# Merge stage in three phases, with four Strassen pairs for the attention gate and GpSimd adding h's two parts

### What does this kernel compute?

```python
b_gla = (rmsnorm(o_gla, g_gla).reshape(B, T, GLA_V) * jax.nn.silu(gr)) @ w_gla_o
...
b_na = o_na.reshape(B, T, NA_W) @ w_na_o
mix = (jax.nn.sigmoid(m_gla) * b_gla + jax.nn.sigmoid(m_na) * b_na) @ w_out
x = x + gt1 * mix
```

### What was edited?

The loop becomes three unrolled phases. First the GLA output's projection for all eight tiles, gated at once by the sigmoid of m_gla. Then m_na for four pairs of tiles by Strassen's seven products, each over a quarter of the channels (k) and half of the tokens. Last the attention output's projection for all eight tiles, and the sum. Strassen needs combinations of blocks of h, and h is only kept as its two parts: GpSimd adds them (`whole`) in the first phase, VectorE forms the three combinations and one rearranged block, ScalarE rounds them and VectorE takes their low parts. GpSimd also makes two of the four weight sums of each pair and most of the low parts. The eight `rest` pieces are spread over the second and third phases.

```diff
-            with pool.Fori(0, NK) as j:
-                lo(1, j * 2 + C_POST + 1)
-                lo(0, j * 2 + C_POST + 2)
...
+            def whole(k):
+                pool.tensor_tensor(hf[:, k:k + 4, :], h_hi[:, k:k + 4, :].bitcast(F32), h_lo[:, k:k + 4, :].bitcast(F32), ALU.add)\
+                    .then_inc(tm_set, 1)
+            lo(C_GO % 2, C_GO + 1)
+            pool.wait_ge(ko_ps, 1)
+            pool.wait_ge(pv_ps, 19)
+            whole(0)
+            lo((C_GO + 1) % 2, C_GO + 2)
+            whole(4)
...
+            for c in range(-1, M_PAIRS):
+                m_unit_low(c, "A12")
+                if c < 0:
+                    lo((C_GO + 2) % 2, C_GO + 3)
+                    m_pooled(0, "S1", "A21", "A22", ALU.add)
+                    lo((C_GO + 3) % 2, C_GO + 4)
+                m_unit_low(c + 1, "A11")
+                if c >= 0:
+                    m_pooled(c + 1, "S1", "A21", "A22", ALU.add)
+                m_unit_low(c + 1, "S1")
+                m_pooled(c + 1, "S3", "A11", "A21", ALU.subtract)
+                m_unit_low(c + 1, "S3")
+                m_unit_low(c + 1, "A22")
+                m_unit_low(c + 1, "S4")
...
-            def merge(at, first=False):
-                if not first:
-                    pe.wait_ge(sn_set, at(1, 0))
-                project(1, at(2, C_POST + 1), hh, hl, PJ, 0, k1=3 if first else NK, stop=not first, done=None if first else mna_ps)
...
+            def half_product(j, w_hi, w_lo, a_hi, a_lo, k0, k1, done):
+                for k in range(k0, k1):
+                    for b in range(2):
+                        out = PJ[:, (j % 2 * 2 + b) * BANK:(j % 2 * 2 + b) * BANK + HALF]
+                        tok = slice(b * HALF, (b + 1) * HALF)
+                        pe.matmul(out, w_hi[:, j % 2 * 4 + k, :], a_hi[:, k, tok], start=k == 0, stop=False)
+                        pe.matmul(out, w_hi[:, j % 2 * 4 + k, :], a_lo[:, k, tok], start=False, stop=False)
+                    for b in range(2):
+                        out = PJ[:, (j % 2 * 2 + b) * BANK:(j % 2 * 2 + b) * BANK + HALF]
+                        tok = slice(b * HALF, (b + 1) * HALF)
+                        mm = pe.matmul(out, w_lo[:, j % 2 * 4 + k, :], a_hi[:, k, tok], start=False, stop=k == 3)
+                if k1 == 4:
+                    mm.then_inc(done, 1)
...
+            for j in range(NK):
+                slot = (C_GO + j // 2) % 2
+                weights = whi[:, slot, :, :], wlo[:, slot, :, :], og_hi, og_lo
+                if j % 2 == 0:
+                    pe.wait_ge(lo_done, C_GO + j // 2 + 1)
+                if j == 0:
+                    pe.wait_ge(og_lod, 3)
+                    half_product(j, *weights, 0, 2, bg_ps)
                     values(19)
-                    project(1, None, hh, hl, PJ, 0, k0=3, start=False, done=mna_ps)
                     pe.wait_ge(og_lod, 4)
-                    pe.wait_ge(pt_cp, 20)
-                if not first:
-                    rest(at, 0)
-                    rest(at, 1)
-                    pe.wait_ge(t1_set, at(1, 0))
-                project(0, at(2, C_POST + 2), lambda k: og_hi[:, k, :], lambda k: og_lo[:, k, :], PJ, 1, k1=4, done=bg_ps)
-                def columns():
-                    pe.wait_ge(ada2_rows, at(1, 1))
-                    pe.matmul(PA[:, 1536:1544].rearrange("p (a c) -> p a c", c=2), rest_rows[:, :],
-                              ident[:, :].rearrange("p (a r) -> p a r", a=4)[:, :, 0:2], start=True, stop=True).then_inc(ada2_ps, 1)
-                def attended(k0, k1):
-                    project(0, None, lambda k: ona_hi[:, k, :], lambda k: ona_lo[:, k, :], PA, 0, k0=k0, k1=k1, w0=4,
-                            start=k0 == 0, stop=k1 == 4, done=bn_ps if k1 == 4 else None)
-                if first:
-                    pe.wait_ge(on_lo, 4)
-                    attended(0, 2)
-                    pe.wait_ge(cond_again, 2)
-                    pe.wait_ge(ko_cp, 1)
-                    rest(at, 0)
-                    rest(at, 1)
-                    attended(2, 4)
-                    columns()
-                else:
-                    pe.wait_ge(ada2_cp, at(1, 0))
-                    columns()
-                    pe.wait_ge(t2_set, at(1, 0))
-                    attended(0, 4)
-            merge(lambda m, c: c, first=True)
-            with pe.Fori(0, NK - 1) as j:
-                merge(lambda m, c: j * m + (m + c))
+                    half_product(j, *weights, 2, 4, bg_ps)
+                else:
+                    if j == 1:
+                        pe.wait_ge(pt_cp, 20)
+                    else:
+                        pe.wait_ge(t1_set, j - 1)
+                    half_product(j, *weights, 0, 4, bg_ps)
...
+            m_near, m_far = slice(0, HALF), slice(HALF, TOK)
+            m_operand = {"P1": (h_hi[:, 0:4, m_near], h_lo[:, 0:4, m_near]), "P2": (h_hi[:, 4:8, m_near], h_lo[:, 4:8, m_near]),
+                         "P3": (h_hi[:, 4:8, m_far], h_lo[:, 4:8, m_far]), "P4": (h_hi[:, 0:4, m_far], h_lo[:, 0:4, m_far]),
+                         "P5": (M_hi[:, 0], M_lo[:, 0]), "P6": (M_hi[:, 1], M_lo[:, 1]), "P7": (M_hi[:, 2], M_lo[:, 2])}
+            def mixed(name, p, set_by=None):
+                i = m_product(name, p) - 1
+                if i < 4:
+                    pe.wait_ge(t1_set, (7, 7, 8, 8)[i])
+                elif i >= 5:
+                    before, p_before = M_PRODUCTS[(i - 5) % 7], (i - 5) // 7
+                    if before == "P1":
+                        pe.wait_ge(ev_set, p_before + 1)
+                    else:
+                        pe.wait_ge(add_set, m_added(LAST_READ[before], p_before))
+                if set_by is not None and p == 0:
+                    pe.wait_ge(tm_lo, set_by)
+                if name == "P6":
+                    pe.wait_ge(s2_low, p + 1)
+                else:
+                    pe.wait_ge(lo_done, m_low(OF[name], p))
+                w_hi, w_lo = m_hi[OF[name]], m_lo[OF[name]]
+                b_hi, b_lo = m_operand[name]
+                out = m_bank(i)
+                for k in range(4):
+                    pe.matmul(out, w_hi[:, k, :], b_hi[:, k, :], start=k == 0, stop=False)
+                    pe.matmul(out, w_hi[:, k, :], b_lo[:, k, :], start=False, stop=False)
+                    mm = pe.matmul(out, w_lo[:, k, :], b_hi[:, k, :], start=False, stop=k == 3)
+                mm.then_inc(up_ps, 1)
...
+            for p in range(M_PAIRS):
+                mixed("P1", p)
+                if p == 1:
+                    rest(1)
+                mixed("P5", p, 1)
+                if p == 0:
+                    rest(0)
+                mixed("P6", p, 2)
+                if p == 3:
+                    rest(4)
+                mixed("P7", p, 3)
+                mixed("P4", p, 4)
+                if p == 2:
+                    rest(3)
+                mixed("P3", p)
+                if p == 1:
+                    rest(2)
+                mixed("P2", p)
+            pe.wait_ge(on_lo, 4)
+            for j in range(NK):
+                if j % 2 == 0:
+                    pe.wait_ge(lo_done, L_NO + j // 2 + 1)
+                if j < 2:
+                    pe.wait_ge(add_set, m_added(("C12", "C11")[j], M_PAIRS - 1))
+                else:
+                    pe.wait_ge(t2_set, j - 1)
+                half_product(j, *no_weights(j // 2), ona_hi, ona_lo, 0, 4, bn_ps)
+                if j in (0, 3, 6):
+                    rest(5 + j // 3)
...
+            def tm_high(n):
+                act.wait_ge(tm_set, n + 3)
+                if n < 3:
+                    act.activation(M_hi[:, n], M_val[:, n], ACT.Copy).then_inc(tm_hi, 1)
+                else:
+                    act.activation(h_hi[:, 0:4, HALF:TOK], hf[:, 4:8, 0:HALF], ACT.Copy).then_inc(tm_hi, 1)
+            def go_high(a):
+                act.wait_ge(bg_ps, 2 * a - 2)
+                hi((C_GO + a) % 2, (C_GO + a) // 2 + 1)
...
+            gate_sigmoid(0)
+            gate_sigmoid(1)
+            tm_high(0)
+            go_high(2)
+            gate_sigmoid(2)
+            tm_high(1)
+            gate_sigmoid(3)
+            tm_high(2)
+            tm_high(3)
+            gate_sigmoid(4)
+            go_high(3)
+            gate_sigmoid(5)
+            m_unit_high(0, "A11")
+            m_unit_high(0, "S1")
+            gate_sigmoid(6)
+            gate_sigmoid(7)
+            m_unit_high(0, "S2")
+            m_unit_high(0, "S3")
+            m_unit_high(0, "A22")
+            m_unit_high(0, "S4")
...
+            def first_gates():
+                near, far = slice(0, HALF), slice(HALF, TOK)
+                gated_gla(0)
+                dve.wait_ge(tm_set, 1)
+                dve.tensor_tensor(M_val[:, 0], hf[:, 0:4, far], hf[:, 0:4, near], ALU.subtract).then_inc(tm_set, 1)
+                gated_gla(1)
+                dve.wait_ge(tm_set, 3)
+                dve.tensor_tensor(M_val[:, 1], hf[:, 4:8, far], M_val[:, 0], ALU.subtract).then_inc(tm_set, 1)
```

(281 more changed lines are left out.)

243 lines of the change are left out of this document (144 added, 99 removed).

### What did one profiled run look like?

The page is one execution under the profiler, slowest core; times in us unless marked ns, Lnnn a source line. Parts: engine busy times, 40 slices in busy tenths (PEclk is TensorE's granted clock), DMA queues, the critical chain, the costliest instruction groups (busy, mean ns, idle before and its releaser), DMA issues.

```text
span 1005.8 us, 18390 instructions
## 1 busy us (share of the span) xinstructions
PE 983.5 (98%) x7187; PEld 915.0 (91%) x7187; DVE 560.2 (56%) x1041; ACT 434.9 (43%) x668; POOL 484.4 (48%) x337
## 2 busy tenths in 40 slices
PE   4999999999999999999999999999999999999998
PEld 3999999999788889999988899999999999888886
DVE  7507358964365652322325898777777777913002
ACT  4243264442676664222241455555555556611110
POOL 1475831222342322323243467888888887433231
PEclk9999999999999999999999999999999999999999
DMA  9977222213001114665672122233222231322231
GB/s 340 309 87 102 63 63 64 62 46 84 12 23 42 43 43 154 218 226 163 212 248 87 42 84 75 84 90 91 85 84 85 84 96 53 126 72 75 88 126 58
DMA packets 132066, 105.38 MB, mean 105 GB/s; under 512 B 6902, under 2 KB 112283, under 8 KB 131739
## 3 DMA queue, kind: packets, MB, share of 16 engines
q1 hardware_dynamic: 127112, 97.32, 32.5%
q0 software_dynamic: 1568, 3.15, 2.1%
q10 hardware_dynamic: 3315, 3.94, 1.1%
HBM read 99.91 MB, written 3.42 MB: 103 GB/s over the span
## 4 chain that ended last, share of the span: by engine, by line
PE 91%; DVE 3%; issue 2%; SPq 1%; POOL 1%; DMA 1%; ACT 1%; DVEq 0%; POOLq 0%; ACTq 0%
PE PJ L724 11%; PE PJ L729 10%; PE PJ L725 10%; PE PA L1246 6%; PE PA L1247 6%; PE PA L1248 6%; PE PA L1139 4%; PE PA L1140 4%; PE PA L1141 4%; PE PJ L1139 3%; PE PJ L1141 3%; PE PJ L1140 3%; PE PA L1048 2%; PE PJ L1031 2%; PE PA L862 2%
## 5 line engine op out<-in xcount | busy, mean ns | idle before, releaser
L554 POOL TENSOR_TENSOR wlo<-wraw,whi 128x1024 fp32r<-128x1024 f32 x66 | 165.8, 2513 | 340.4 <-ACT whi L1299 251.7
L724 PE MATMUL PJ<-h_hi,whi 128*128 128x320 f32 x640 | 196.4, 315 | 0.4 <-ACT qk_rs L1454 0.4
L725 PE MATMUL PJ<-h_lo,whi 128*128 128x320 f32 x640 | 192.7, 309 | 0.0
L729 PE MATMUL PJ<-h_hi,wlo 128*128 128x320 f32 x640 | 145.8, 309 | 0.0
L724 PEld LDWEIGHTS PJ<-h_hi,whi 128*128 128x128 f32 x640 | 120.2, 188 | 3.1 <-issue 1.4
L725 PEld LDWEIGHTS PJ<-h_lo,whi 128*128 128x128 f32 x640 | 120.3, 188 | 0.0
L1299 ACT ACTIVATE whi<-wraw 128x1024 fp32r<-128x1024 f32 x51 | 53.7, 1053 | 143.9 <-PE PJ L729 79.1
L729 PEld LDWEIGHTS PJ<-h_hi,wlo 128*128 128x128 f32 x640 | 107.0, 188 | 0.0
L1690 ACT ACTIVATE whi<-wraw 128x1024 fp32r<-128x1024 f32 x21 | 22.3, 1061 | 98.7 <-PE PA L1141 51.6
L681 POOL TENSOR_TENSOR behind<-behind_val,behind 128x512 fp32r<-128x512 f32 x40 | 52.1, 1301 | 19.0 <-ACT behind L1669 19.0
L1248 PE MATMUL PA<-h_hi,behind 128*128 128x320 f32 x192 | 59.3, 309 | 0.0
(11 more groups left out here) (439 smaller groups left out, 2774.7 us busy)
## 6 DMA issues: line engine op xcount, KB each, us to landing
wraw<-in_w_in_dram SPq DMA_DIRECT2D x82, 256.0 KB, 3.1
ada_rest<-in_w_ada_dram SPq DMA_DIRECT2D x32, 512.0 KB, 5.1
wraw<-in_w_up_dram SPq DMA_DIRECT2D x48, 256.0 KB, 3.5
wraw<-in_w_down_dram SPq DMA_DIRECT2D x42, 256.0 KB, 3.1
raw_even<-in_w_up_dram SPq DMA_DIRECT2D x40, 256.0 KB, 3.6
ada<-in_w_ada_dram SPq DMA_DIRECT2D x8, 1024.0 KB, 9.6
out_dram<-x ACTq DMA_DIRECT2D x10, 256.0 KB, 2.5
x_rows<-in_x_sample_dram SPq DMA_DIRECT2D x2, 1024.0 KB, 7.0
```

Source lines behind the costliest of these rows:

```text
L554: pool.tensor_tensor(wlo[:, slot, 0:k, :], wraw[:, slot, 0:k, :], whi[:, slot, 0:k, :].bitcast(F32), ALU.subtract).then_inc(lo_done, 1)
L724: pe.matmul(out, whi[:, slot, w0 + k, :], hi(k)[:, tok], start=start and k == k0, stop=False)
L725: pe.matmul(out, whi[:, slot, w0 + k, :], lo(k)[:, tok], start=False, stop=False)
L729: mm = pe.matmul(out, wlo[:, slot, w0 + k, :], hi(k)[:, tok], start=False, stop=stop and k == k1 - 1)
```

### What were the times without the change?

| what | us |
|---|---|
| median of 3 runs | 1008.49 (1008.0 to 1009.47) |
| the profiled execution | 1007.67, its span 1005.8 |
| TensorE matmul busy | 983.5 (98%) |
| VectorE busy | 560.2 (56%) |
| ScalarE busy | 434.9 (43%) |
| GpSimd busy | 484.4 (48%) |

### What did the forecast say?

The prediction took TensorE to bound the merge: 7.1 us saved by dropped matmuls against 6 us of waits for weight chunks, -7.1 + 6 = -1.1 us, gave 1007.4 us, with a range of 1004 to 1012.5.

### What happened to the run time?

The edit hardly moved the run time (+0.36%).

The changed kernel takes 1011.73 us (median of 7 runs, 1011.3 to 1012.33) against 1008.08 us for the kernel before beside it: a ratio of 1.0036, interval 1.0026 to 1.0046. It is slower by about 3.7 us. The profiled execution has 1011.45 us, its span 1009.6 us. TensorE ran 48 matmuls fewer and was busy 4.4 us less, yet the span grew by 3.8 us.

What follows compares the result with a forecast made beforehand.

Steps and rivals of the forecast that it cites:

- prediction of no change: Whole kernel: 1007.4 us, no change that counts; chance 0.4 for within 0.2%.
- The gain: Merge: four pairs by Strassen drop 48 matmuls at 0.148 us each, 7.1 us off TensorE's path.
- The start of the chain: First phase: two GpSimd additions of about 6 us each, from about 384.1; third weight chunk ready at about 404.
- the +6 us set against the gain: First phase: TensorE waits some 5.5 us for the second and third weight chunks, about half a microsecond for the fourth.
- The strongest way to a slower kernel: First phase: eight VectorE operations of 1280 take 28 us, delaying Strassen another 6 us: 1013.5 us; slower, chance 0.28.

### Why the prediction of no change was wrong

**The main cause.** The changed kernel is slower (1011.7 against 1008.1 us) because of the preparation of h's combinations for the Strassen products. It lengthens VectorE's row of work in the first phase, the GLA output's projection: VectorE is busy for 28.8 us there, with 4.9 us of idling for GpSimd's second addition, against 9.9 us without the preparation. TensorE waits for that row, and the phase takes 40.0 us where it takes 29.2 with no wait. A kernel with all else of the change but without this preparation took 1000.7 us, beside 1011.5 for the changed kernel and 1007.7 for the one before on the same chip. So the preparation costs 10.9 us and the dropped matmuls give 7.1.

**The gain was right.** The prediction took 48 dropped matmuls at 0.148 us, 7.1 us. 1007.72 - 1000.66 = 7.06 us is what came when nothing stood in the way. The second phase ran without a wait, as predicted.

**The start of the chain was nearly right.** The prediction had two GpSimd additions of 6 us and the third weight chunk ready at about 404, and from this 5.5 us of waits for the second and the third chunk (each chunk serves two tiles). The additions took 5.75 and 7.01 us and the chunk was ready at 404.5. With the gating of the third tile put ahead of a combination on VectorE, the waits for these chunks were 0.62 and 4.81 us, 5.4 in all.

**The step that failed** is the +6 us set against the gain: it counted TensorE's waits for weight chunks, and in the sum VectorE's row stood at nothing. That row ended the waits, and the phase lost 10.9 us in place of 6. Each tile needs the PSUM banks of the tile two before it, which are free when VectorE has gated that one. The gating of the third tile stood on VectorE behind three combinations, so the fifth tile waited 6.97 us, to 406.7, though its chunk was ready at 404.5. With the chunk's high part moved ahead on ScalarE the chunk was ready at 403.0, in a run in which the merge began 1.4 us later, and TensorE still waited, longer than before (8.01 us). With the gating moved ahead of the last combination, the wait fell to 4.81 us and 2.47 us of wait appeared two tiles later; the first phase stayed at 40.1 us. In all six runs with the preparation the eighth tile started 0.05 or 0.06 us after VectorE's gating of the sixth (in the changed kernel 420.00 after 419.95). What bounds the phase is VectorE's row up to that gating, not one wait in it.

**The strongest way to a slower kernel was the right mechanism.** The prediction named VectorE's operations stretched beside GpSimd: eight of 1280 numbers would take 28 us and cost another 6 us, which it priced at 1013.5 us (its own sum gives 1013.4). It came out at 1011.7: the eight took 19.8 us, three of them undisturbed at 1.47 to 1.49 us, and the cost beyond the 6 us was 4.9. The trace before already had the sign for it, subtractions of 640 numbers at 1767 ns in the mean, where others of this size (`og_lo`) took 816 ns.

**Two parts of the cost.** With both additions on VectorE the kernel took 1008.5 us, as before the change within the interval; its first phase was 35.5 us against 40.0 with them on GpSimd and 29.2 without any preparation. So 4.6 us come from the place of the additions: VectorE idles 4.9 us for GpSimd's second one and then starts its row 4.6 us later. (The time fell by only 3.2 us, since that run lost 1.5 us behind the merge.) The other 6.3 us remain with the additions on VectorE: additions, combinations and low parts stand in one row with the gating, and VectorE was busy for 34.1 of the 35.5 us. An estimate from the changed kernel's rows: four combinations and four low parts took 19.8 us where eight at 1.48 us would take 11.8, so about 8 us of VectorE's row is time lost beside GpSimd. No run takes this part away alone.

**The engines hold each other up.** A VectorE subtraction of 1280 numbers with both inputs in SBUF took 1.48 us alone and 2.55 to 3.71 where it met a GpSimd instruction. In all twelve such cases among the combinations, in six runs, it ended 1.34 or 1.35 us after that GpSimd instruction, of which 1.2 to 2.4 us were left when it started. When an edit moved the GpSimd instruction by one subtraction, the long time moved with it (3.63 and 1.48 us changed places). The gating, with one input in PSUM, took 0.76 to 0.83 us, beside GpSimd or not. GpSimd pays too: a sum of 512 numbers (`m_s`) took 2.52 us instead of 1.30 without the preparation, and the second addition 7.01 instead of 5.75. The Trainium skill, "SBUF — State Buffer", section "Who interferes with whom", says that a VectorE instruction with two SBUF inputs contends with a GpSimd instruction that reads SBUF, as its second input comes through a shared read interface. The trace agrees, with these numbers.

**The choice of engine.** An undisturbed addition of 2560 numbers took 5.75 us on GpSimd and 2.81 us on VectorE. The Trainium skill, "GPSIMD Engine Reference", section "Engine selection", puts GpSimd at about twice VectorE's time for two inputs; the trace agrees, with a ratio of 2.05.

### What carries over to other kernels?

Before dropping matmuls from a stage that TensorE bounds, add up what each other engine must do up to the first product that needs the new operands, with the times that its instructions take beside a busy GpSimd, and compare it with the matmul time of that stage: here VectorE's row was too long, and another order in it only moved the wait. Work given to GpSimd to spare VectorE did not help here, because VectorE needed the result: an undisturbed addition took twice as long there, and VectorE idled until the second one was done. Where a wait is shortened and the time stays, look for the same engine ending a wait further on.

### What did the runs show of the hardware that was not expected?

In the 7.0 us wait the granted clock went from 1.00 to 0.50 between 403 and 404 us, after TensorE had run its last matmul before the wait (to 399.7), and 14 matmuls then ran 0.267 us apart instead of 0.147, for 3.9 us. That is 1.8 us of slower matmuls, and it cost nothing here: with 44 idle matmuls in the wait the clock stayed at 1.00, and the first phase was as long as without them (40.1 against 40.0 us), since VectorE's row ended where it had ended. Before a fall of the clock is counted as a loss, look whether TensorE is what is late afterwards.
